# Multi-scale causal pooling as f32 band-matrix products on TensorE instead of shifted adds on VectorE

### What is the reference?

```python
POOL_WINDOWS = (2, 4, 8, 16)   # one for each group of 128 channels of u
def multiscale_pool(u, w_pool_mix, pool_scale):   # u: (B, S, 512)
    ...
    hi = jnp.arange(S) + 1
    for g, w in enumerate(POOL_WINDOWS):
        lo = jnp.maximum(hi - w, 0)
        win_sum = csg[:, hi] - csg[:, lo]
        count = hi - lo
        pooled = win_sum / count - uf[:, :, c0:c1]
        outs.append(einsum('bsc,cd->bsd', pooled, w_pool_mix[g]))
    return concatenate(outs, -1) * pool_scale
...
y_pool = multiscale_pool(u_pool, ...) @ w_br_pool
merged = gates[..., :D] * y_pool + gates[..., D:] * y_sb
mix = merged @ w_out
```

### Which lines change?

The tiles of u now have tokens on the partitions: U is projected as V is, with h as the stationary operand, 128 tokens x 512 channels for each of four tiles. The new unit PL makes one group's pooled values as products of u (f32, stationary) with a constant f32 band matrix (moving): for each of the four tiles one product of 128 columns, and one of 16 partitions and 16 columns for the tokens before the tile; the first tile of the sequence has its own band and no second product. That is 16 units and 124 f32 products. Panels 2 and 3 project 16 tokens of the panel before once more, in a fifth U unit, for the halo. ScalarE evicts PL to bf16. All of VectorE's pooling, its halo copies and the semaphore plt are gone; PM waits for the eviction of PL, and the loads of x for panel 2 wait for the last PL of panel 1. Two constant tables (295 KB and 262 KB) replace one of 33 KB.

```diff
 for _p in range(NP):
+    if _p == 0:
+        _add("PL", 0, 4)
     for _dc in range(9):
...
         if _p == 0 and _dc in (1, 2):
             _add("PM", _dc - 1, 4)
+        if _p == 0 and _dc == 1:
+            _add("PL", 1, 4)
...
     if _p + 2 < NP:
         for _kind in "UQKV":
-            _add(_kind, _p + 2, 4)
+            _add(_kind, _p + 2, 5 if _kind == "U" else 4)
+        _add("PL", _p + 2, 4)
     _add("T2", _p, 4)
...
# tensor
-                elif kind in ("Q", "K", "U"):
+                elif kind in ("Q", "K"):
...
+                elif kind == "PL":
+                    if a == 0:
+                        e.wait_ge(da, ACTS[("U", p, 3 if p < 2 else 4, 0)])
+                    if p == 0 and a == 0:
+                        e.wait_ge(s_bnd, 16)
+                        e.wait_ge(s_bn0, 16)
+                    g = slice(a * 128, (a + 1) * 128)
+                    for k in range(4):
+                        first = p == 0 and k == 3
+                        i = e.matmul(bank(u)[:, k * 128:(k + 1) * 128], utile(p, k)[:, g], BAND0[:, a, :] if first else BAND[:, a, 16:144],
+                                     start=k == 0, stop=first, skip_group_check=True)
+                        if not first:
+                            back = utile(0, 0) if p == 1 and k == 3 else utile(p, k + 1)
+                            i = e.matmul(bank(u)[:, k * 128 + 112:(k + 1) * 128], back[0:16, g], BAND[0:16, a, 0:16],
+                                         start=False, stop=True, skip_group_check=True)
+                elif kind == "U" and a == 4:
+                    for k in range(8):
+                        i = e.matmul(bank(u)[0:16, :], HT[(p - 1) % 2][:, k, 0:16], wblk(u, 4 * k, 512), start=k == 0, stop=k == 7)
+                elif kind in ("V", "U"):
+                    if kind == "U":
+                        e.wait_ge(da, ACTS[("T1", p, 3, 0)])
...
                 elif kind == "PM":
-                    e.wait_ge(plt, 4 * p + a + 1)
+                    e.wait_ge(da, ACTS[("PL", p, a, 0)])
...
# scalar
-                    if kind == "T2" and a == 0 and p + 2 < NP:
-                        e.wait_ge(plt, 4 * p + 12)
...
-                    e.activation(upool(p, a)[:, 0:512], bank(u), AF.Copy).then_inc(da, 1)
+                    e.activation(utile(p, a), bank(u) if a < 4 else bank(u)[0:16, :], AF.Copy).then_inc(da, 1)
+                elif kind == "PL":
+                    e.activation(plt_of(p)[:, a * 512:(a + 1) * 512], bank(u), AF.Copy).then_inc(da, 1)
...
# vector
-            def pooling(p, g, part):
-                ...
-                for q, g, part in POOL_AT.get(n, []):
-                    pooling(q, g, part)
...
# sync
-                        e.wait_ge(plt, 8)
+                        e.wait_ge(dmm, DONE[("PL", 1, 3, 0)])
...
# host
+    s, t = np.arange(128)[:, None], np.arange(-16, 128)[None, :]
     for g, w in enumerate(WIN):
+        inside = (s >= t) & (s < t + w)
+        band[:, g, :] = inside / np.float32(w) - (s == t)
+        band0[:, g, :] = (inside / np.minimum(128 - t, w).astype(np.float32) - (s == t))[:, 16:]
```

More of the change, by code:

```diff
@@ L65 @@
 AT_U = {u: n for n, u in enumerate(UNITS)}
-COST = {"T1": 1, "T2": 1, "PM": 1, "BP": 4, "BS": 4, "GA": 6, "GB": 6, "U": 6, "Q": 6, "K": 6, "V": 6, "O": 4, "UP": 8, "DN": 12}
+COST = {"T1": 1, "T2": 1, "PM": 1, "PL": 2, "BP": 4, "BS": 4, "GA": 6, "GB": 6, "U": 6, "Q": 6, "K": 6, "V": 6, "O": 4, "UP": 8, "DN": 12}
 BANK = {}
@@ L115 @@
         for _c, _kind in enumerate("UQKV"):
-            _chunk(("win", _c), [(_kind, _p + 2, i, 0) for i in range(4)])
+            _chunk(("win", _c), [(_kind, _p + 2, i, 0) for i in range(5 if _kind == "U" else 4)])
     for _f in range(8):
@@ L191 @@
         assert SLOTS[AT_U[("V", _p, 3, 0)]] <= END_OF[_p - 1] + 1
[L195 to L199, removed]
 def build_nc():
@@ L214, in build_nc @@
     bgate_d = dram_in("bgate", [128, 16])
-    invcnt_d = dram_in("invcnt", [128, 64])
+    band_d = dram_in("band", [128, 576])
+    band0_d = dram_in("band0", [128, 512])
     ident_d = dram_in("ident", [128, 128], BF16)
@@ L249, in build_nc @@
         BGT = sb("BGT", [128, 16], F32)
-        ICN = sb("ICN", [128, 64], F32)
-        UH = sb("UH", [128, 64], F32)
+        BND = sb("BND", [128, 576], F32)
         ST = sb("ST", [128, 192], F32)
@@ L277, in build_nc @@
         FFS = [H2f[:, t * 512:(t + 1) * 512] for t in range(4)]
+        BAND = BND[:].rearrange("p (g t) -> p g t", g=4)
+        BAND0 = X1[:, 2048:2560].rearrange("p (g t) -> p g t", g=4)
         G1, G2, G3, G4 = [GN[:, i * 1024:(i + 1) * 1024] for i in range(4)]
@@ L290, in plt_of, with utile @@
             return ATB[:, 2048:4096] if p == 1 else ATB[:, 0:2048]
-        def upool(p, i):
+        def utile(p, i):
             if p == 1:
-                return X1[:, i * 528:(i + 1) * 528]
-            return ATf[:, 6144 + i * 528:6672 + i * 528] if i < 3 else H2f[:, (i - 3) * 528:(i - 2) * 528]
+                return X1[:, i * 512:(i + 1) * 512]
+            return ATf[:, 6144 + i * 512:6656 + i * 512] if i < 4 else ATf[0:16, 1024:1536]
         def bank(u):
@@ L302, in st @@
             return ST[:, base + i:base + i + n]
-        MS1, MSO, MSP, MSX, MSA, MSB, R1, RO, RX, RD, VA, VB, T16 = 0, 16, 32, 48, 64, 80, 96, 112, 128, 144, 160, 164, 168
+        MS1, MSO, MSP, MSX, MSA, MSB, R1, RO, RX, RD, VA, VB = 0, 16, 32, 48, 64, 80, 96, 112, 128, 144, 160, 164
         def slot(m):
@@ L311, in wblk @@
             return WS[:, base:base + n]
-        s_idn, s_msk, s_icn, s_psc, s_bgt, s_wpm = sem("idn"), sem("msk"), sem("icn"), sem("psc"), sem("bgt"), sem("wpm")
+        s_idn, s_msk, s_bnd, s_bn0, s_psc, s_bgt, s_wpm = sem("idn"), sem("msk"), sem("band"), sem("band0"), sem("psc"), sem("bgt"), sem("wpm")
         s_gain = [sem("gain%d" % i) for i in range(4)]
@@ L321, in build_nc @@
         dmm, da, dv, rel, dnc = sem("dense_mm"), sem("dense_act"), sem("dense_vec"), sem("relu"), sem("down_chunk")
-        sq, hb1, hb6, xa, mt_d, plt, vs = (sem("squares"), sem("h"), sem("h2"), sem("x1"), sem("merged"), sem("pooled"),
+        sq, hb1, hb6, xa, mt_d, vs = (sem("squares"), sem("h"), sem("h2"), sem("x1"), sem("merged"),
                                            sem("vec_chain"))
@@ L420, in tensor @@
                         i = e.matmul(bank(u), wblk(u, 4 * k + a), HT[p % 2][:, k, :], start=k == 0, stop=k == 7)
-                elif kind == "V":
+                elif kind == "PL":
[19 more added lines that the diff above has]
+                        e.wait_ge(da, ACTS[("T1", p, 3, 0)])
                     for k in range(8):
@@ L807, in sync @@
             e.dma_start(out=MSK[:], in_=msk_d).then_inc(s_msk, 16)
-            e.dma_start(out=ICN[:], in_=invcnt_d).then_inc(s_icn, 16)
+            e.dma_start(out=BND[:], in_=band_d).then_inc(s_bnd, 16)
+            e.dma_start(out=X1[:, 2048:2560], in_=band0_d).then_inc(s_bn0, 16)
             for m in range(len(CHUNKS)):
@@ L864, in _consts @@
     msk[:, 0:128] = c <= p
-    invcnt = np.zeros((128, 64), np.float32)
+    s, t = np.arange(128)[:, None], np.arange(-16, 128)[None, :]
+    band, band0 = np.zeros((128, 4, 144), np.float32), np.zeros((128, 4, 128), np.float32)
     for g, w in enumerate(WIN):
-        t = 15 - np.arange(16)
-        invcnt[:, g * 16:(g + 1) * 16] = (1.0 / np.minimum(t + 1, w))[None, :]
-    return ident, msk, invcnt
+        inside = (s >= t) & (s < t + w)
+        band[:, g, :] = inside / np.float32(w) - (s == t)
+        band0[:, g, :] = (inside / np.minimum(128 - t, w).astype(np.float32) - (s == t))[:, 16:]
+    return ident, msk, band.reshape(128, 576), band0.reshape(128, 512)
 def _turn(a):
@@ L890 @@
     nc = _NC_CACHE["main"]
-    ident, msk, invcnt = _consts()
+    ident, msk, band, band0 = _consts()
     gains = np.stack([np.broadcast_to(f(g)[None, :], (128, D)) for g in
@@ L903 @@
         "w_up": np.ascontiguousarray(up), "w_down": np.ascontiguousarray(down), "w_pool_mix": f(w_pool_mix),
-        "gains": gains, "pscale": pscale, "bgate": bgate, "invcnt": invcnt, "ident": ident, "msk": msk,
+        "gains": gains, "pscale": pscale, "bgate": bgate, "band": band, "band0": band0, "ident": ident, "msk": msk,
     }
```

### Where does the old version spend its time?

The page is one execution under the profiler, slowest core; times in us unless marked ns, Lnnn a source line. Parts: engine busy times, 40 slices in busy tenths (PEclk is TensorE's granted clock), DMA queues, the critical chain, the costliest instruction groups (busy, mean ns, idle before and its releaser), DMA issues.

```text
span 1241.8 us, 20533 instructions; the slowest of 8 cores (1228.7 to 1241.8 us)
## 1 busy us (share of the span) xinstructions
PE 1045.0 (84%) x6352; PEld 482.8 (39%) x6352; DVE 691.2 (56%) x984; ACT 569.9 (46%) x1009; POOL 403.4 (32%) x431
## 2 busy tenths in 40 slices
PE   1898577887999888869699999895999988949995
PEld 1443223433444333334344444342444433424442
DVE  2436835685665466378666556567566563263304
ACT  3555343554555445446465544444555642233210
POOL 0133234122334456432233445551234452200003
PEclk9999688897999989989799998897999999979998
DMA  8823189545884927934366273472132314813431
GB/s 223 216 52 77 26 189 213 207 97 111 168 153 87 168 81 195 277 133 129 105 170 181 66 196 112 127 254 85 69 133 72 136 52 135 288 68 125 147 136 68
DMA packets 29866, 171.67 MB, mean 138 GB/s; under 512 B 4288, under 2 KB 4288, under 8 KB 16192
## 3 DMA queue, kind: packets, MB, share of 16 engines
q1 hardware_dynamic: 23184, 129.32, 30.3%
q0 software_dynamic: 6576, 41.03, 20.0%
HBM read 173.62 MB, written 37.75 MB: 170 GB/s over the span
## 4 chain that ended last, share of the span: by engine, by line
PE 60%; DVE 17%; DMA 9%; issue 9%; ACT 3%; POOL 1%; DVEq 1%; SPq 0%; POOLq 0%; ACTq 0%
PE pd L449 19%; PE pd L454 13%; PE pd L431 6%; PE pd L420 4%; PE pt L387 4%; PE pd L444 4%; DVE RR L659 4%; DMA WS<-w_down 3%; PE pd L439 3%; PE po L400 3%; PE pz L376 3%; DMA WS<-wbf 2%; DMA WS<-w_gb 2%; DMA ATB<-x 2%; DVE ATB L638 1%
## 5 line engine op out<-in xcount | busy, mean ns | idle before, releaser
L659 DVE TENSOR_TENSOR_SCAN RR<-pz,RR,MSK 128x512 f32<-128x512 f32 x192 | 235.6, 1269 | 110.1 <-ACT pz L487 107.6
L760 POOL TENSOR_TENSOR AA<-RR 128x1024 bf16<-128x1024 f32 (+3 forms) x160 | 267.4, 1671 | 8.1 <-DVE RR L659 2.4
L454 PE MATMUL pd<-WS,ATB 128*128 128x512 bf16 x1024 | 237.6, 385 | 9.9 <-DMA WS<-w_down 9.6
L449 PE MATMUL pd<-H,WS 128*128 128x512 bf16 x1024 | 236.5, 389 | 2.8 <-ACT H L517 2.5
L487 ACT ACTIVATE pz<-pz 128x512 f32<-128x512 f32 (+3 forms) x320 | 151.6, 514 | 136.2 <-PE pz L376 136.2
L718 DVE TENSOR_TENSOR ATB<-pd,HB 128x512 bf16<-128x512 f32 x128 | 88.2, 689 | 130.7 <-ACT HB L547 130.6
L431 PE MATMUL pd<-HT,WS 128*128 128x512 bf16 x512 | 127.4, 401 | 27.8 <-DMA WS<-w_gb 9.7
L449 PEld LDWEIGHTS pd<-H,WS 128*128 128x128 bf16 x1024 | 98.3, 99 | 123.7 <-issue 13.6
L494 ACT ACTIVATE AS<-pt 128x1024 bf16<-128x1024 bf16 (+3 forms) x160 | 144.1, 901 | 4.2 <-PE pt L387 4.2
L454 PEld LDWEIGHTS pd<-WS,ATB 128*128 128x128 bf16 x1024 | 95.9, 99 | 125.8 <-issue 17.2
L659 DVE TENSOR_TENSOR_SCAN RR<-pz,MSK 128x512 f32<-128x512 f32 (+3 forms) x128 | 98.2, 809 | 76.8 <-ACT pz L487 74.5
(11 more groups left out here) (85 smaller groups left out, 982.0 us busy)
## 6 DMA issues: line engine op xcount, KB each, us to landing
WS<-wbf SPq DMA_DIRECT2D x54, 1024.0 KB, 5.3
wbf<-WS SPq DMA_DIRECT2D x22, 1024.0 KB, 8.6
WS<-wbf SPq DMA_DIRECT2D x20, 768.0 KB, 6.4
WS<-w_up POOLq DMA_DIRECT2D x12, 1024.0 KB, 9.3
WS<-w_down POOLq DMA_DIRECT2D x12, 1024.0 KB, 11.0
WS<-w_gb POOLq DMA_DIRECT2D x12, 768.0 KB, 11.0
X<-x SPq DMA_DIRECT2D x16, 512.0 KB, 10.9
out<-X SPq DMA_DIRECT2D x16, 512.0 KB, 9.9
```

Source lines behind the costliest of these rows:

```text
L449: i = e.matmul(bank(u), wblk(u, 8 * (a % 4) + k), H2[:, k, :], start=k == 0, stop=k == 7)
L454: i = e.matmul(bank(u), AT[:, 8 * (j % 4) + f, a * 128:(a + 1) * 128], wblk(u, 4 * f, 512), start=j % 4 == 0 and f == 0, stop=j % 4 == 3 a ...
L659: e.tensor_tensor_scan(out=r[:, hd, c0 + 1:513], data0=PZ[(2 * n + hd) % 3][:, c0:512], data1=MSK[:, 0:512 - c0], initial=1.0 if t["diag"] ...
L760: e.tensor_tensor(out=AA[n % 3][:, :, c0:512], in0=r[:, :, c0:512], in1=r[:, :, c0 + 1:513], op=ALU.subtract).then_inc(su_d, 1)
```

### How long did it take before?

| | us |
|---|---|
| measured, median of 3 (lowest to highest) | 1245.83 (1243.27 to 1247.43) |
| the profiled execution, its own time | 1243.33 |
| its span on the slowest core (all 8: 1228.7 to 1241.8) | 1241.8 |
| TensorE busy, share of the span | 1045.0, 84% |
| VectorE busy | 691.2, 56% |
| ScalarE busy | 569.9, 46% |
| GpSimd busy | 403.4, 32% |
| chain that ended last: TensorE, VectorE, DMA, issue | 60%, 17%, 9%, 9% |
| mean granted TensorE clock, slowest core | 0.929 |
| VectorE, lines of pooling (L624 to L643), busy in all | 59.0 |
| L420, projections Q, K and U, 384 matmuls of 512 columns | 90.0 |
| eight matmuls of 512 columns of L431 at the low clock (from 126.22 us) and of L420 at full clock (from 560.77 us) | 3.59 and 1.86 |

### What was predicted before the run?

VectorE was taken to set the end around the change. Relief of 41 us and transfers of 10 us, against 37 us of products and 4 us for the halo groups, gave -10 us: 1236 us, range 1218 to 1258.

### Faster or slower?

New time over old: 1.0269, so slower.

The changed kernel takes 1280.38 us (median, 1275.32 to 1296.04) against 1245.64 us: the ratio is 1.0269, with a 95% interval of 1.0229 to 1.0308. It is slower by 35 us by the medians and by 33 us by the ratio.

What follows compares the result with a forecast made beforehand.

Steps and rivals of the forecast that it cites:

- VectorE's pooling is on the chain and its 59 us go: The chain of waits runs through pooling from about 106 to 156 us; 59 us of VectorE work are removed.
- this gives 41 us: In the pooling stretches: TensorE's 39.8 us of idle time and 16 us from its clock, 41 of 56 us counted.
- Denser: In and behind the pooling stretches: a TensorE with less idle time may get back its clock, 16 us in all.
- 10 us of transfer waits come back: Loads of x start earlier, into idle queues; of 4.9 and 14.3 us of transfer waits on the chain, 10 return.
- 124 f32 products cost 0.3 us each, 37 us: Added on TensorE: 64 products of 128 columns and 60 of 16, taken between bounds of 10 and 56 us.
- the upper bound, 56 us: All 124 added products at 0.45 us each, the price of a 512-column bf16 product at the low clock.
- Both bounds: For the 124 products: 10 us at 0.084 us per bf16 128x128 product, 56 us at 0.45 us each.
- four passes for true FP32: Added products on TensorE: four passes each at 0.084 us would be 42 us, 5 us more in the sum.
- The strongest way to slower: Products at 0.45 us or more on TensorE's in-order queue, no transfer gain: +19, about 1265 us; slower had chance 0.25.

### Why was the prediction wrong?

The forecast was 10 us faster, 1236 us with a range of 1218 to 1258 and 0.65 for faster. The kernel became slower, 1280.38 us: 35 us by the medians, 33 us by the ratio of 1.0269.

**The main cause.** The pooling products hold TensorE for 66.5 us, and what the kernel gets back for them is only some 37 us (66.5 us and 3.8 us for the fifth U unit were added, and it is 33 us slower; with tiles of u and band tables in bf16 17.8 and 3.8 us were added, and it was 17 us faster, which gives 38). What makes the f32 products dear is that 60 halo products of 16 rows and 16 columns alternate with 64 products of 128 rows. With the halo products left out, the 64 took 15.3 us and the kernel 1224.14 and 1229.7 us. With 52 of the 60 made over 128 rows, the rows beyond the 16 multiplied by zeros, all 124 took 30.5 us and the kernel was 0.6% faster than before (ratio 0.9943, 0.9914 to 0.9971). The 66.5 us split roughly so:

- 15 us are the large products (64 at 0.24 us) and 13 to 15 us the tiny ones (60 at up to 0.25 us): an f32 product costs the same for 16 columns as for 128. The weight loads are the likely price, about 0.19 us each in the record and two to a product for both shapes: they were busy for 3.73 of 3.81 us where large products stood alone. No run varied them, so this is not shown.
- 15 to 18 us are the changes between a stationary tile of 128 rows and one of 16: an alternating pair takes 0.74 us, and 0.52 when the four large products of a unit stand ahead of its halo products. That order has two changes in a unit instead of eight and saves 0.15 us for each change fewer. The Trainium skill ("TensorEngine Tiling (Array Packing)", Key Properties) says that changing the tiling mode drains TensorE. The runs show a cost at each change of the row count, but not that it is such a drain.
- 21 us are the clock: 60 pairs at 0.74 and 4 single products at 0.25 us would be 45.4 us at full clock, 66.5 were measured. In panel 1 the granted clock was 0.50 over 18.1 us in which TensorE was busy for 18.1 us. With the same products one unit at a time between bf16 units they took 46.9 us, and the kernel was about 20 us faster than the changed one (1259.0 us).

**Step by step.**

- That VectorE's pooling is on the chain and its 59 us go was right: VectorE fell from 691.2 to 633.2 us, and from 17% to 9% of the chain.
- That this gives 41 us, from up to 39.8 us of idle time of TensorE and from its clock, was nearly right as a sum. TensorE's idle time fell by 30.6 us. The whole relief, that is the products and the 3.8 us of the fifth U unit together, less what the kernel lost or plus what it gained, is 34 to 41 us in the changed kernel and in each of the five variants. The clock, however, came back only in the variants: its mean on the slowest core was 0.929 before, 0.931 to 0.948 in the five variants and 0.918 in the changed kernel. "Denser" was taken from the busy share of the engine, and a share of 1.00 came with a clock of 0.50.
- That 10 us of transfer waits come back was wrong. The wait for gate weights grew from 9.7 to 15.5 us. The loads of x started at 165.18 us instead of 156.47, since the last product of panel 1 came later than VectorE's last pooled tile had. But an early start doesn't bring the wait back either: without the halo products these loads started at 138.33 us, and the wait was 16.1 us. What sets it stays open.
- That 124 f32 products cost 0.3 us each, 37 us, is the step that failed: they took 66.5 us, 0.54 each. Even the upper bound, 56 us at the price of a 512-column bf16 matmul at the low clock, was too low. Both bounds came from rows of products that run in groups of one shape. For such products 0.3 us was no bad figure (0.24 was measured); what the rows behind the bounds didn't show was f32 products that alternate between 128 and 16 rows, and the prediction counted the small products as products but not as changes of shape. Nor did it price its own products at the low clock, which the slowest core of the changed kernel had over 50.9 of their 66.5 us.
- The Trainium skill's four passes for true FP32 ("FP8 and Floating Point Precision", TensorE Precision Notes) were worth 42 us in the prediction, an estimate from 0.084 us a pass. The runs show 15.3 us for 64 products alone and 66.5 for all 124, so no fixed price by passes explains the result.
- The strongest way to slower, products of 0.45 us or more and nothing back from the transfers, about 1265 us, is what happened, with a higher price: 66.5 + 3.8 - 37 = 33 us.

That the move to TensorE as such was at fault is ruled out by the bf16 variant, which has every product, eviction and wait of the changed kernel and took 1226.98 us (ratio 0.9867, 0.9828 to 0.9905). It also shows that the price of the alternation depends on the type: the pair took 0.27 us there. What stays open is why the clock drops. It needs neither 16 rows nor f32: it fell to 0.50 within a stretch of f32 products that all had 128 rows (one core of eight, 10.0 us of it, TensorE busy throughout), and within the bf16 stretch of panel 1. And it isn't bound to come: one core of the changed kernel ran 10.9 us of alternating pairs at 1.00. Over the f32 products it took 50.9 us of their time in the changed kernel and none without the halo products, but those stretches were also four times shorter (3.7 to 4.7 us), so whether the shapes or the length matter isn't shown.

### What carries over to other kernels?

Price small matmuls by what stands beside them: an f32 product cost here the same for 16 columns as for 128, and going back and forth between stationary tiles of 128 rows and of 16 raised a pair from 0.45 to 0.74 us. If a correction touches few rows, try it over all 128 with zeros (the cheapest exact f32 form here), or put the small products of a bank in a group behind the large ones. Don't count on TensorE's clock because the engine will be busy, since it stood at 0.50 over stretches that were 100% busy; slotting such work between full-size units brought it back here.

### What did the runs show of the hardware?

- An f32 product with a 128-column stationary tile is recorded as two matmuls with two weight loads and takes 0.22 to 0.25 us at full clock among its like, for 128 columns and for 16.
- With alternating row counts a pair of f32 products takes 0.74 us, with equal row counts 0.45, though the second form moves more data. In bf16 the alternating pair takes 0.27 us.
- The granted clock was 0.50 with TensorE 100% busy: over 18.10 of 18.10 us of alternating f32 pairs, and over 10.00 of 10.00 us of f32 products of 128 rows on one core. The same pairs on another core ran at 1.00 over 10.90 of 10.90 us. The Trainium skill ("TensorE: Matmul & The Clock Gate", What's actually happening) ties the low state to an idle array. By the busy share of this trace it doesn't agree, unless the array counts as idle while it waits for weights, which no run here shows.
